# Differential attention: the two score halves in separate passes, with six single score banks

### What is the reference?

```python
s = jnp.einsum('bhcqd,bhckd->bhcqk', qblk, kt).astype(jnp.float32) * scale
s = jnp.where(kpos[None, :] <= qpos[:, None], s, -jnp.inf)
p = jax.nn.softmax(s, axis=-1)
a = p[:, :, 0] - lam * p[:, :, 1]
return jnp.einsum('bhqk,bhkv->bhqv', a.astype(vt.dtype), vt)
...
o = rms_norm(o, subln_g) * (1.0 - lam_init)
```

### What was edited?

The two halves are no longer made side by side. For each tile the block loop runs twice, once for each half. Scores go to six single banks instead of two pairs, and are made five blocks ahead instead of one. The exponential takes 512 columns at a time, and its output goes to four buffers of 512 columns instead of three of 1024. Two accumulator banks replace three; they are cleared and read out once for each pass. The first pass leaves its divided result in SBUF, the second combines it. In the epilogue the product with the reciprocal and the sum of squares move from ScalarE to VectorE, the reciprocal square root is taken once for four pieces, and the last copy moves from ScalarE to VectorE.

```diff
@@ -671,21 +671,21 @@
     kh = [P.sb("kh%d" % i, [128, NTA], BF16) for i in range(2)]
     vh = [P.sb("vh%d" % i, [128, NBLK, 129], BF16) for i in range(2)]
     qh = [P.sb("qh%d" % i, [128, NT], BF16) for i in range(2)]
-    NPT = 3
-    pTb = [P.sb("pT%d" % i, [128, 2, 512], BF16) for i in range(NPT)]
-    rr = [P.sb("rr%d" % i, [128, 4]) for i in range(4)]
-    od = [P.sb("od%d" % i, [128, 128]) for i in range(4)]
-    odb = [P.sb("odb%d" % i, [128, 128], BF16) for i in range(4)]
+    NST = 6
+    DEPTH = 5
+    NPT = 4
+    pTb = [P.sb("pT%d" % i, [128, 512], BF16) for i in range(NPT)]
+    rr = [P.sb("rr%d" % i, [128, 8]) for i in range(2)]
+    o0 = [P.sb("o0_%d" % i, [128, 4, 128]) for i in range(2)]
+    od = [P.sb("od%d" % i, [128, 4, 128]) for i in range(2)]
+    odb = [P.sb("odb%d" % i, [128, 4, 128], BF16) for i in range(2)]
     sq4 = P.sb("sq4", [128, 128])
     ydT = [P.sb("ydT%d" % i, [128, 512], BF16) for i in range(2)]
-    stb = [[P.pst("st%d_%d" % (c, i), 2 * i + c, 0, [128, 512]) for i in range(2)] for c in range(2)]
-    st2 = [P.pst2(i) for i in range(2)]
-    accb = [P.pst("accb%d" % i, 4 + i, 0, [128, 512]) for i in range(3)]
-    accs = {}
-    for c in range(2):
-        for i in range(4):
-            n = c * 4 + i
-            accs[(c, i)] = (accb[n // 3], (n % 3) * 129)
+    stb = [P.pst("st%d" % i, i, 0, [128, 512]) for i in range(NST)]
+    accA = P.pst("accA", 6, 0, [128, 512])
+    accB = P.pst("accB", 7, 0, [128, 512])
+    accs = [(accA, 0), (accA, 129), (accA, 258), (accB, 0)]
+    ptd = P.pst("ptd", 7, 256, [128, 512], BF16)
     nq = 0
     for h in range(8):
         k_h, v_h, q_h = kh[h % 2], vh[h % 2], qh[h % 2]
@@ -694,48 +694,51 @@
         P.dma("sp", q_h[:], QT[h], writes=[q_h])
         for t in range(NTL_OWN):
             nkb = NPB + 4 * t + 4
-            for a in accb:
-                mset("dve", a[:, 0:387], 0.0, [a])
-
-            def s_mm(kb):
-                i0 = max(0, kb - (NPB + 4 * t))
-                for c in range(2):
-                    st = stb[c][kb % 2]
+            par = nq % 2
+            r_ = rr[par]; o0_ = o0[par]; od_ = od[par]; ob_ = odb[par]
+            for c in range(2):
+                mset("dve", accA[:, 0:387], 0.0, [accA])
+                mset("dve", accB[:, 0:129], 0.0, [accB])
+
+                def s_mm(kb, c=c):
+                    i0 = max(0, kb - (NPB + 4 * t))
+                    st = stb[kb % NST]
                     mm(st, st[:, i0 * 128:512], [(k_h[c * 64:(c + 1) * 64, kb * 128:(kb + 1) * 128],
                                                    q_h[c * 64:(c + 1) * 64, t * 512 + i0 * 128:(t + 1) * 512])], [k_h, q_h])
-            s_mm(0)
-            for kb in range(nkb):
-                if kb + 1 < nkb:
-                    s_mm(kb + 1)
-                i0 = max(0, kb - (NPB + 4 * t))
-                diag = kb >= NPB + 4 * t
-                bias_ap = cs[:, C_AB:C_AB + 1] if kb < NPB else zcol[:, 0:1]
-                s2 = st2[kb % 2]
-                pT = pTb[kb % NPT]
-                act(pT[:, :, i0 * 128:512], s2[:, :, i0 * 128:512], AF.Exp, [s2, cs, zcol], [pT], scale=0.125, bias=bias_ap)
-                if diag:
-                    tt("pool", pT[:, :, i0 * 128:(i0 + 1) * 128], pT[:, :, i0 * 128:(i0 + 1) * 128],
-                       trib[:].unsqueeze(1).to_broadcast([128, 2, 128]), ALU.mult, [pT, trib], [pT])
-                for c in range(2):
+                for kb in range(min(DEPTH, nkb)):
+                    s_mm(kb)
+                for kb in range(nkb):
+                    if kb + DEPTH < nkb:
+                        s_mm(kb + DEPTH)
+                    i0 = max(0, kb - (NPB + 4 * t))
+                    diag = kb >= NPB + 4 * t
+                    bias_ap = cs[:, C_AB:C_AB + 1] if kb < NPB else zcol[:, 0:1]
+                    st = stb[kb % NST]
+                    pT = pTb[kb % NPT]
+                    act(pT[:, i0 * 128:512], st[:, i0 * 128:512], AF.Exp, [st, cs, zcol], [pT], scale=0.125, bias=bias_ap)
+                    if diag:
+                        tt("pool", pT[:, i0 * 128:(i0 + 1) * 128], pT[:, i0 * 128:(i0 + 1) * 128], trib[:], ALU.mult, [pT, trib], [pT])
                     for i in range(i0, 4):
-                        a, lo = accs[(c, i)]
-                        mm(a, a[:, lo:lo + 129], [(pT[:, c, i * 128:(i + 1) * 128], v_h[:, kb, :])], [pT, v_h], start=False, skip=True,
+                        a, lo = accs[i]
+                        mm(a, a[:, lo:lo + 129], [(pT[:, i * 128:(i + 1) * 128], v_h[:, kb, :])], [pT, v_h], start=False, skip=True,
                            inc=(i == 3))
-            yd = ydT[nq % 2]; nq += 1
-            ptd = P.pst("ptd", 7, 0, [128, 512], BF16)
+                for i in range(4):
+                    a, lo = accs[i]
+                    recip(r_[:, i:i + 1], a[:, lo + 128:lo + 129], [a], [r_])
+                    if c == 0:
+                        ts("dve", o0_[:, i, :], a[:, lo:lo + 128], r_[:, i:i + 1], None, ALU.mult, None, [a, r_], [o0_])
+                    else:
+                        tt("dve", r_[:, i:i + 1], r_[:, i:i + 1], lam[:, 3:4], ALU.mult, [r_, lam], [r_])
+                        stt("dve", od_[:, i, :], a[:, lo:lo + 128], r_[:, i:i + 1], o0_[:, i, :], ALU.mult, ALU.add, [a, r_, o0_], [od_])
+                        P.op("dve", lambda e, i=i, od_=od_, r_=r_: e.scalar_tensor_tensor(out=sq4[:], in0=od_[:, i, :], scalar=1.0, in1=od_[:, i, :],
+                                                                                         op0=ALU.mult, op1=ALU.mult, accum_out=r_[:, 4 + i:5 + i]),
+                             reads=[od_], writes=[sq4, r_])
+            rsqrt(r_[:, 4:8], r_[:, 4:8], 1.0 / 128, [r_], [r_])
+            yd = ydT[par]; nq += 1
             for i in range(4):
-                a0, lo0 = accs[(0, i)]; a1, lo1 = accs[(1, i)]
-                r_ = rr[i]; o_ = od[i]; ob = odb[i]
-                recip(r_[:, 0:1], a0[:, lo0 + 128:lo0 + 129], [a0], [r_])
-                recip(r_[:, 1:2], a1[:, lo1 + 128:lo1 + 129], [a1], [r_])
-                tt("dve", r_[:, 1:2], r_[:, 1:2], lam[:, 3:4], ALU.mult, [r_, lam], [r_])
-                amul(o_[:], a0[:, lo0:lo0 + 128], r_[:, 0:1], [a0, r_], [o_])
-                stt("dve", o_[:], a1[:, lo1:lo1 + 128], r_[:, 1:2], o_[:], ALU.mult, ALU.add, [a1, r_, o_], [o_])
-                act(sq4[:], o_[:], AF.Square, [o_], [sq4, r_], accum_out=r_[:, 2:3])
-                rsqrt(r_[:, 2:3], r_[:, 2:3], 1.0 / 128, [r_], [r_])
-                stt("dve", ob[:], o_[:], r_[:, 2:3], gsub[:], ALU.mult, ALU.mult, [o_, r_, gsub], [ob])
-                tr(ptd, ptd[:, i * 128:(i + 1) * 128], ob[:], identb[:], [ob, identb], inc=True)
-            cp("act", yd[:], ptd[:], [ptd], [yd])
+                stt("dve", ob_[:, i, :], od_[:, i, :], r_[:, 4 + i:5 + i], gsub[:], ALU.mult, ALU.mult, [od_, r_, gsub], [ob_])
+                tr(ptd, ptd[:, i * 128:(i + 1) * 128], ob_[:, i, :], identb[:], [ob_, identb], inc=(i == 3))
+            cp("dve", yd[:], ptd[:], [ptd], [yd])
             P.dma("pool", YTd[t][:, h, :], yd[:], reads=[yd], on=yd)
     if upto <= 3:
         return finish(nc, P)
```

### What did one profiled run look like?

The page is one execution under the profiler, slowest core; times in us unless marked ns, Lnnn a source line. Parts: engine busy times, 40 slices in busy tenths (PEclk is TensorE's granted clock), DMA queues, the critical chain, the costliest instruction groups (busy, mean ns, idle before and its releaser), DMA issues.

```text
span 11351.6 us, 141361 instructions; the slowest of 8 cores (11186.6 to 11351.6 us)
## 1 busy us (share of the span) xinstructions
PE 7331.5 (65%) x49753; PEld 3782.5 (33%) x50015; DVE 1838.1 (16%) x4114; ACT 5409.9 (48%) x7926; POOL 849.8 (7%) x1236
## 2 busy tenths in 40 slices
PE   1355545466656666666666666666543788868998
PEld 1122222122223334333433343333311233335555
DVE  3344333211110000000000000000011111111111
ACT  3123333323357777777777787777522111112221
POOL 0000000100000000000000000000000111111111
PEclk6677777789888888888888887888755777878787
DMA  5300000222210000000000000000102211140000
GB/s 175 98 19 12 15 15 15 49 56 56 56 61 3 21 3 21 3 21 3 3 21 3 21 2 21 3 3 3 30 30 65 69 52 60 56 87 31 24 30 23
DMA packets 92874, 380.08 MB, mean 33 GB/s; under 512 B 12300, under 2 KB 15508, under 8 KB 73752
## 3 DMA queue, kind: packets, MB, share of 16 engines
q0 software_dynamic: 56288, 165.85, 5.7%
q1 hardware_dynamic: 35896, 205.17, 5.2%
HBM read 301.67 MB, written 117.57 MB: 37 GB/s over the span
## 4 chain that ended last, share of the span: by engine, by line
PE 43%; ACT 28%; DVE 10%; issue 10%; DMA 5%; POOL 2%; another core or an unknown queue 1%; ACTq 1%; DVEq 1%; SPq 0%; POOLq 0%
PE pbank L315 33%; ACT arena L322 23%; PE pbank L313 8%; DVE arena L337 5%; DMA VA<-arena 3%; ACT arena L325 2%; PE pbank L319 2%; DVE arena L328 2%; ACT arena L341 2%; POOL arena L328 1%; DVE arena L346 1%; ACTq L252 1%; DVE arena L343 1%; DMA arena<-w_in 1%
## 5 line engine op out<-in xcount | busy, mean ns | idle before, releaser
L315 PE MATMUL pbank<-arena 128*128 128x512 bf16 (+5 forms) x22720 | 5230.5, 402 | 1333.1 <-ACT arena L322 286.4
L322 ACT ACTIVATE arena<-pbank,arena 128x1024 bf16<-128x1024 f32 (+4 forms) x3216 | 3403.7, 1085 | 653.1 <-PE pbank L315 587.8
L315 PEld LDWEIGHTS pbank<-arena 128*128 128x128 bf16 (+3 forms) x22982 | 2062.9, 105 | 3780.5 <-issue 2858.1
L313 PE MATMUL pbank<-arena 128*128 128x129 bf16 x24832 | 2040.0, 228 | 915.9 <-ACT arena L322 690.5
L313 PEld LDWEIGHTS pbank<-arena 128*128 128x128 bf16 x24832 | 1535.5, 100 | 1818.5 <-issue 1817.7
L322 ACT ACTIVATE arena<-pbank 128x512 f32<-128x512 f32 (+3 forms) x1416 | 673.5, 479 | 1805.4 <-PE pbank L315 1800.2
L319 PE MATMUL pbank<-arena 128*128 128x128 bf16 (+1 forms) x2201 | 322.3, 276 | 1759.8 <-DVE arena L346 572.7
L328 POOL TENSOR_TENSOR arena<-arena 128x256 bf16<-128x256 bf16 (+3 forms) x672 | 561.7, 838 | 5160.0 <-ACT arena L322 4346.0
L322 ACT ACTIVATE arena<-arena 128x1 f32<-128x1 f32 (+7 forms) x1480 | 598.2, 404 | 681.0 <-DVE arena L337 468.9
L341 ACT COPY arena<-pbank 128x512 bf16<-128x512 bf16 (+3 forms) x425 | 246.0, 579 | 1398.5 <-DVE arena L343 711.4
L319 PEld LDWEIGHTS pbank<-arena 128*128 128x128 bf16 (+1 forms) x2201 | 192.2, 124 | 1958.1 <-issue 1944.7
(11 more groups left out here) (38 smaller groups left out, 788.0 us busy)
## 6 DMA issues: line engine op xcount, KB each, us to landing
arena<-HT SPq DMA_DIRECT2D x64, 1024.0 KB, 4.9
VA<-arena POOLq DMA_DIRECT2D x64, 258.0 KB, 6.2
arena<-VA SPq DMA_DIRECT2D x8, 2064.0 KB, 11.4
arena<-x_pre SPq DMA_DIRECT2D x8, 2048.0 KB, 9.2
HT<-arena POOLq DMA_DIRECT2D x16, 1024.0 KB, 5.5
arena<-x_own SPq DMA_DIRECT2D x8, 2048.0 KB, 9.3
KT<-arena POOLq DMA_DIRECT2D x16, 1024.0 KB, 6.2
arena<-KT SPq DMA_DIRECT2D x8, 2048.0 KB, 8.1
```

The source lines that it names most:

```text
L313: f = lambda e, l=l, r=r, st=st, sp=sp: e.matmul(out=out_ap, lhsT=l, rhs=r, start=st, stop=sp, skip_group_check=True)
L315: f = lambda e, l=l, r=r, st=st, sp=sp: e.matmul(out=out_ap, lhsT=l, rhs=r, start=st, stop=sp)
L322: P.op("act", lambda e: e.activation(out=out_ap, in_=in_ap, func=func, **kw), reads=reads, writes=writes)
```

### What were the times without the change?

| what | value |
|---|---|
| time, median of 2 runs | 11374.69 us (11294.22 to 11455.16) |
| the profiled execution: its own time, its span | 11353.16 us, 11351.6 us |
| busy over the whole span: TensorE, ScalarE, VectorE, GpSimd | 65%, 48%, 16%, 7% |
| chain that ended last, by engine | TensorE 43%, ScalarE 28%, VectorE 10% |
| 7000 to 7500 us, inside attention: TensorE, ScalarE busy | 332.6 us, 391.1 us of 500 |
| granted TensorE clock in that stretch | 0.87 |
| attention, 3200 to 7900 us: mean of one VectorE reciprocal, scalar-tensor-tensor from PSUM | 165 ns, 350 ns |

### What was predicted before the run?

The prediction took attention to be bound by ScalarE's exponentials and a serial epilogue between tiles. Per tile +0.5 - 6.5 + 2.2 - 1.5 = -5.3 us, times 64 about -340 us, gave 11030 us, between 10800 and 11330.

### Faster or slower?

The changed kernel takes 13654.24 us (median of 11 runs, 13538.41 to 13823.93) against 11361.66 us for the kernel before, measured beside it. It is 20% slower. The prediction was 11030 us, within 10800 to 11330.

What follows compares the result with a forecast made beforehand.

Steps and rivals of the forecast that it cites:

- The step that failed: Steady attention loop: 0.60 us a half-block, 94 x 0.60 = 56.4 us a tile against 55.9, so the loop wins nothing.
- if its clock sinks as it gets busier: TensorE in the attention loop: about 0.51 us a half-block, near its limit too should its clock sink; no size given.
- The rival: Attention loop: half-block of 0.66 us with TensorE the limit, 360 us more, ending at 11400 to 11480 us; no own chance.
- wait for scores: ScalarE in the attention loop: waits 0.27 us in two blocks of 2.38 us; the deeper score pipeline should remove it.
- The gap between tiles: Last exponential of a tile to the next tile's first: 14.8 us falls to about 8.3, counted as -6.5 us a tile.
- The change from one pass to the next: Switch between the two passes of a tile: costs 2.2 us anew for last products, a first score, accumulator readout and clearing.
- the predicted sign: Whole kernel: faster, with chances 0.66 for faster by over 2%, 0.26 for within 2%, 0.08 for slower by over 2%.

### Why was the prediction wrong?

**The main cause.** The change issues the score products of the two halves in separate passes, each alone on 64 of the array's 128 rows. That changes three things on TensorE. Two such products, issued one right behind the other on different rows, ran at the same time (four in 1.03 us at 1.2 GHz, against six single ones in 2.74 us after the change), so TensorE's score time doubled. The switches between 64-row and 128-row products, about 0.12 us each, doubled too. And with single 64-row products the granted clock stayed at 0.50, which is 1.2 GHz, for almost the whole of attention, where it had been 0.87 in a like stretch (7000 to 7500 us of both traces). A half-block of keys became 1.09 us of TensorE work, 2.17 us a block against 1.19 us before, and ScalarE waits 0.40 us before nearly every exponential. A tile takes 114.0 us instead of 76.0, and 64 tiles cover the 2301 us by which the span grew. Shown from both sides: with the single products put on 128 rows by zeros in the queries, and nothing else changed in the loop, the changed kernel took 11047.34 us at a clock of 0.82 to 0.86; and the kernel before, with only its two score products moved apart, took 14189.45 us at 0.50.

**The step that failed.** The prediction took 0.60 us for a half-block, the work on 128 keys in one half, 94 of them a tile, on the ground that ScalarE would need 0.59 and TensorE 0.51, the latter read as half of the 1.01 us that a block took "where it doesn't wait". The measured half-block is 1.09 us. 94 x 0.49 us is 46 us a tile; with the 70.7 us that were forecast (76.0 - 5.3) this gives 116.8, where 114.0 were measured. One thing that gives some back is the start of a pass, where four exponentials run at once in 2.42 us; no run prices it alone. The reading of TensorE was wrong in three ways. The 1.01 us held a wait of some 0.13 us: at the high clock eight value products take 0.55 us up to the next scores, and a pair of scores, in the kernel with the discarded products, 0.33 up to the next values, 0.88 together. In it the two score products ran side by side, which the change ends. And it held two switches, where two half-blocks hold four. At 1.2 GHz the second score product's own time costs 0.43 us and the two further switches about 0.23, which is the difference between 1.52 us a block with pairs and 2.17 with single products. The clock was a condition only ("if its clock sinks as it gets busier"), and the 0.60 left TensorE 0.09 us for it; it stood at half, with the engine busy 460 of 500 us.

**The rival named the mechanism and missed its size.** The prediction's way to the other side was a half-block of 0.66 us, as TensorE at a lower clock no longer runs two 64-row products side by side, at 11400 to 11480 us. The loss of the side-by-side run was right. With a discarded product on the idle rows, which keeps every switch and brings the clock back, the half-block is indeed 0.66 us, and the undisturbed run took 11263.08 us, 115 us more than the kernel before in its undisturbed runs; the rival had asked for 25 to 105 more. That its 0.66 came from a lower clock was not so: this is TensorE's time at the full 2.4 GHz. What was left out is that a single 64-row product keeps the clock down: 0.66 us became 1.09. The clock is the larger part. A block took 1.19 us before, 1.32 us with the clock brought back and 2.17 us in the changed kernel, so 0.13 us go to the lost overlap with its switches (TensorE's own work grew by 0.44, from 0.88 to 1.32 us, but the rest hid behind ScalarE), and 0.85 us to the clock.

**Busy time was no sign of the clock.** TensorE was busy for 460 of 500 us at a granted clock of 0.50 after the change, and for 333 of 500 at 0.87 before. The Trainium skill, "TensorE: Matmul & The Clock Gate", section "Part 1: The HAM clock gate (the "warmup" mystery)", says that the clock is set by how busy the engine has recently been, and that activity releases it. By busy time alone that would have given the changed kernel the higher clock; the traces show the reverse, the measurement decides, and the rows in use have to be read beside the busy time. The Trainium skill, "TensorEngine Tiling (Array Packing)", section "Key Properties", says that tiles on different rows can work in parallel and that a change of the tiling mode drains the engine. The traces agree with both: ten products in five pairs took 2.32 us at 1.2 GHz, the time of five, and a switch between 64-row and 128-row products cost 0.12 us.

**What the deeper pipeline did.** It removed the wait for scores as forecast, once TensorE was fast enough: in the kernel with full rows ScalarE ran 56 exponentials in 32.25 us, (32.25 - 0.69)/55 = 0.57 us each, against 0.59 in the prediction. In the changed kernel as it is, that is worth nothing, as the wait moved to the value products, which give the output buffers free.

**The gap between tiles** was forecast at 8.3 us instead of 14.8 and is 9.8 (10.0 with full rows, 7020.81 to 7030.77): the batched epilogue works, but gains 5.0 us where 6.5 were forecast. **The change from one pass to the next** was forecast at 2.2 us. With full rows ScalarE waits 1.56, 1.06 and three times 0.17 us there, 3.1 in all: the forecast was too low by 0.9 us, or 60 us in the kernel. These two terms together, about 2.4 us a tile or 150 us, would have left the predicted sign; with full rows and the clock back up, the rest of the change does make the kernel faster, by about 3% on undisturbed dies (about 10760 against 11135 us).

### What carries over to other kernels?

Before moving matmuls that use only part of the rows, look at what runs beside them: here two of them next to each other in the instruction order, on different rows, cost the time of one, and the order alone decided it. A part-row product alone cost twice over, in time on the array and in the clock, and a busy TensorE was no sign that its clock was high; where such products must stand alone, try to fill the other rows (zeros in the streamed operand were enough here). When a prediction puts TensorE near the limit, price its work at both clock levels, and ask which of the two the new mix will be granted.

### What did the runs show of the hardware that was not expected?

- At 1.2 GHz, products of 64x512 in a row take 0.43 us each on the same 64 rows, and 0.43 us for two on different rows, also where one of the two has its result thrown away.
- The granted clock stayed at 0.50 with single 64-row score products between 128-row value products, in three different orders (one by one, two by two, and in the kernel before with the pair moved apart), although TensorE was busy for 429 to 461 of 500 us; in the changed kernel's trace the exceptions are a few microseconds at the ends of 16 of 128 passes, after 18 value products in a row. It rose with a pair side by side (in attention at 0.85 to 0.92) and with 128 rows of which half were zero (0.82 to 0.86).
- Doing more work made the kernel faster: with 6016 full-size score products more, all discarded, the time fell from 13654 to 11631 us (11263 in the undisturbed one).
- Each change between 64-row and 128-row products cost TensorE about 0.12 us at 1.2 GHz; two score products in a row instead of one, which halves these changes, took 0.23 us off two half-blocks. By an estimate the stop lasts about as long at 2.4 GHz: two stops, four value products and a pair of scores took 0.66 us, and at twice the speed the columns, 0.86 us at 1.2 GHz, would need 0.43.
